# Two residues and one transpose moved in the order of a two-block transformer kernel

**Profiler page.** The page is one execution under the profiler, slowest core; times in us unless marked ns, Lnnn a source line. Parts: engine busy times, 40 slices in busy tenths (PEclk is TensorE's granted clock), DMA queues, the critical chain, the costliest instruction groups (busy, mean ns, idle before and its releaser), DMA issues.

```text
span 750.7 us, 15016 instructions
## 1 busy us (share of the span) xinstructions
PE 742.7 (99%) x6374; PEld 733.2 (98%) x6374; DVE 601.2 (80%) x897; ACT 376.9 (50%) x506; POOL 30.6 (4%) x22
## 2 busy tenths in 40 slices
PE   8999999999999999999999999999999999999998
PEld 8999999999999999999999999999999999999997
DVE  5756889889897788998998788979787886687554
ACT  6558255745676533443434547356556553434330
POOL 0000000004000000000000000201110000000000
PEclk9999999999999999999999999999999999999999
DMA  9844373342843459999987336655344565678511
GB/s 336 319 153 146 110 275 113 113 139 108 309 174 115 169 173 389 334 349 329 335 306 271 138 127 230 224 174 219 103 173 139 205 224 173 224 281 301 201 58 56
DMA packets 24113, 156.07 MB, mean 208 GB/s; under 512 B 3568, under 2 KB 3696, under 8 KB 6000
## 3 DMA queue, kind: packets, MB, share of 16 engines
q1 hardware_dynamic: 24048, 155.13, 57.6%
HBM read 154.07 MB, written 1.05 MB: 207 GB/s over the span
## 4 chain that ended last, share of the span: by engine, by line
PE 95%; DVE 2%; ACT 1%; DMA 1%; issue 1%; DVEq 0%; SPq 0%
PE bank L786 17%; PE bank L787 16%; PE bank L788 16%; PE bank L867 9%; PE bank L870 9%; PE bank L869 9%; PE bank L794 3%; PE bank L796 3%; PE bank L797 3%; PE bank L1272 2%; PE bank L1239 1%; PE bank L1249 1%; PE bank L1169 1%; DMA sb_raw<-in_stream 1%; PE bank L1322 0%
## 5 line engine op out<-in xcount | busy, mean ns | idle before, releaser
L1742 DVE TENSOR_TENSOR sb_lo<-sb_raw,sb_hi 128x2048 fp32r<-128x2048 f32 (+1 forms) x116 | 261.7, 2259 | 74.5 <-ACT sb_hi L1406 74.1
L1406 ACT CAST sb_hi<-sb_raw 128x2048 fp32r<-128x2048 f32 (+1 forms) x116 | 217.8, 1882 | 100.7 <-PE bank L870 49.3
L786 PE MATMUL bank<-sb_u_hi,sb_hi 128*128 128x256 f32 (+2 forms) x696 | 195.4, 281 | 0.0
L787 PE MATMUL bank<-sb_u_lo,sb_hi 128*128 128x256 f32 (+2 forms) x696 | 192.7, 277 | 0.0
L788 PE MATMUL bank<-sb_u_hi,sb_lo 128*128 128x256 f32 (+2 forms) x696 | 192.6, 277 | 0.0
L786 PEld LDWEIGHTS bank<-sb_u_hi,sb_hi 128*128 128x128 f32 (+2 forms) x696 | 129.6, 186 | 3.0 <-issue 2.2
L787 PEld LDWEIGHTS bank<-sb_u_lo,sb_hi 128*128 128x128 f32 (+2 forms) x696 | 129.8, 186 | 0.3
L788 PEld LDWEIGHTS bank<-sb_u_hi,sb_lo 128*128 128x128 f32 (+2 forms) x696 | 129.7, 186 | 0.2
L867 PE MATMUL bank<-sb_hid_hi,sb_hi 128*128 128x256 f32 x432 | 119.3, 276 | 0.0
L870 PE MATMUL bank<-sb_hid_hi,sb_lo 128*128 128x256 f32 x432 | 119.2, 276 | 0.0
L869 PE MATMUL bank<-sb_hid_lo,sb_hi 128*128 128x256 f32 x432 | 119.2, 276 | 0.0
(11 more groups left out here) (368 smaller groups left out, 1330.3 us busy)
## 6 DMA issues: line engine op xcount, KB each, us to landing
sb_raw<-in_stream SPq DMA_DIRECT2D x140, 1024.0 KB, 5.2
sb_raw<-in_stream SPq DMA_DIRECT2D x4, 256.0 KB, 6.6
sb_raw<-in_stream SPq DMA_DIRECT2D x2, 512.0 KB, 8.5
sb_mem_t<-in_mem SPq DMA_DIRECT2D x1, 1024.0 KB, 4.8
out<-sb_h SPq DMA_DIRECT2D x4, 256.0 KB, 2.2
sb_const<-in_constants SPq DMA_DIRECT2D x1, 830.0 KB, 10.8
sb_h<-in_x SPq DMA_DIRECT2D x1, 572.0 KB, 3.6
sb_h<-in_x SPq DMA_DIRECT2D x1, 512.0 KB, 7.0
```

The lines of the kernel that those rows point to most:

```text
L786: nc.tensor.matmul(out, a_hi, b_hi, start=(i == 0), stop=False)
L787: nc.tensor.matmul(out, a_hi, b_lo, start=False, stop=False)
L1406: nc.scalar.copy(place(hi, s)[:, 0:n], x[:, 0:n]).then_inc(sem("hi_ready"), 1)
L1742: tt(place(lo, s)[:, 0:n], x[:, 0:n], f32(place(hi, s)[:, 0:n]), ALU.subtract) \
```

**Old kernel.**

- median of 3 runs: 752.95 us (752.0 to 753.3)
- the profiled execution's own time: 752.5 us
- its span: 750.7 us
- TensorE matmul (PE) busy: 742.7 us, 99%
- VectorE (DVE) busy: 601.2 us, 80%
- ScalarE (ACT) busy: 376.9 us, 50%
- GpSimd (POOL) busy: 30.6 us, 4%
- granted TensorE clock: 1.0 of full speed
- chain that ended last: 95% on PE, 2% on DVE

**Task.**

```python
def _hybrid_mixer(u, ...):
    ...
    merged = (g[:, :, 0] * (o_a.reshape(B, S, BRANCH_WIDTH) @ w_up[0]) +
              g[:, :, 1] * (o_b.reshape(B, S, BRANCH_WIDTH) @ w_up[1]) +
              g[:, :, 2] * (o_c.reshape(B, S, BRANCH_WIDTH) @ w_up[2]))
    return merged @ w_out

def _memory_attention(h, mem, g_q, g_kv, w_q, w_kv, w_o):
    ...
    s = jnp.einsum('bshd,bmhd->bhsm', q, kv[:, :, 0]).astype(jnp.float32) * MEM_HEAD_DIM ** -0.5
    pr = jax.nn.softmax(s, axis=-1)
    o = jnp.einsum('bhsm,bmhd->bshd', pr.astype(h.dtype), kv[:, :, 1])
    return o.reshape(B, S, MEM_HEADS * MEM_HEAD_DIM) @ w_o

def _swiglu(u, w_in, w_out):
    a = u @ w_in
    return (jax.nn.silu(a[..., :D_FF]) * a[..., D_FF:]) @ w_out
```

**Modification.** In the table of steps, the residue of the first output block ("out", 0) moves from before the last two merges of the second branch to a place behind the first merge_sum, and merged_lo of the first sum goes ahead of the second merge of the third branch. In the memory stage the residue of ("ffn_in", 0) moves from before the products to a place behind both turns, where the `split` of ("ffn_in", 1) adds it; the first turn goes between the third and the fourth product.

```diff
     block("up", 2, ahead=False, between=[("merge", 1, 0), ("merge", 1, 1), ("rounds", "out", 0), ("turn_o", 1)])
-    split(where["out", 0])
     add("merge", 1, 2), add("merge", 1, 3)
     block("up", 1, ahead=False)
     rounds(where["out", 1])
-    add("merge", 2, 0), add("merge_sum", 0), add("merge", 2, 1), add("merged_lo", 0)
+    add("merge", 2, 0), add("merge_sum", 0)
+    split(where["out", 0])
+    add("merged_lo", 0), add("merge", 2, 1)
     add("merge", 2, 2), add("merge", 2, 3), add("merge_sum", 1)
     split(where["out", 1])
     add("merged_lo", 1)
...
     for u in range(12, 16):
         add("turn_p", u)
-    split(where["ffn_in", 0])
     add("pv", 12), add("pv", 13)
     add("o_mem", 0)
-    add("pv", 14), add("pv", 15)
+    add("pv", 14)
+    add("turn_mem", 0)
+    add("pv", 15)
     add("o_mem", 1)
-    add("turn_mem", 0), add("turn_mem", 1)
+    add("turn_mem", 1)
     split(where["ffn_in", 1])
     block("mem_o", ahead=False)
```

**Effect.** New time over old: 1.0024, so close to no change.

The changed kernel takes 754.77 us (median of 17 runs, 753.78 to 755.27), the kernel before 752.73 us (17 runs, 752.0 to 754.19). The ratio is 1.0024, 95% interval 1.0018 to 1.0030: slower by 1.4 to 2.3 us. The profiled execution took 753.86 us, 0.9 us under the median of its kernel; its span is 752.1 us. The profiled execution of the kernel before, 752.5 us, lay 0.2 us under its own.

What follows compares the result with a forecast made beforehand. TensorE, busy 99%, was taken to bound the kernel, VectorE mattering only where it delays a TensorE start. Delays of 0.25, 0.3 and 0.3 us, about 0.85 us on 752.95, gave 753.8 us, between 752.7 and 754.9.

Steps and rivals of the forecast that it cites:

- The output stage: First output block: moved residue 2.25 us, less merges 0.65 and 0.55, sum and low part 0.8; some 0.25 us later.
- The turn: Memory stage: the first turn, hidden in a 0.56 us wait before, is paid between the products: 0.3 us.
- The residual chain: First feed-forward block: chain slips 0.9 us more than TensorE, slack 0.54 us, so TensorE waits some 0.3 us more.
- No difference above 0.2%: Whole kernel: about 0.85 us slower, 0.11%; chances 0.76 within 0.2%, 0.16 slower, 0.08 faster.
- Late loads: Rival in the experiments: loads released late by the feed-forward residue cost about 1 us in later stages; no chance given.
- A cost of any changed program: Rival in the experiments: any changed program takes about 1 us more wherever it was changed; no chance given.
- the stated range: Kernel time predicted between 752.7 and 754.9 us, around a forecast of 753.8 us.

**Why the prediction was right in its mechanism and short in its size.**

**The main cause.** The change delays TensorE in three places. At the first output block it waits for VectorE, where the moved residue now stands ahead of the low part that this block needs: 0.30 us. In the memory stage a transpose that was hidden in a wait now stands between two products: 0.26 us at the memory output block. At the first feed-forward block TensorE waits for VectorE's residual chain (the sums that end the memory stage, and the low halves made of them), which the second moved residue holds up: 0.45 us. The sum is 1.01 us in two traces of the changed kernel. Each part was shown alone: with only the output stage changed, the 0.30 us stood in the trace, though the kernel's time, a factor 1.0001 (0.9992 to 1.0009), can't show so little; with only the memory stage changed, 0.64 us stood in the trace, and the kernel took a factor 1.0008 more (0.9999 to 1.0016). The change removes no wait that TensorE had on its path. These 1.01 us are about half of the measured 2.04; the cause of the other half was not found.

**What bounds the kernel** was read rightly: TensorE is busy 99% before and after, and VectorE matters only where it sets a TensorE start.

**The output stage**, the first output block starting late behind the moved residue, was forecast at 0.25 us and cost 0.30. The residue takes 2.2 us between the first sum and its low part. Most of it comes back: the merge ahead of them starts 0.57 us earlier against the up-projection, the sum and low part take 0.89 and 0.68 us instead of 1.14 and 1.02, and one merge moved behind, which gives 0.76 us from start to start. The gain of the two operations came from GpSimd, as forecast: its first two additions took 4.61 us while VectorE ran the residue, 2.55 us without it, and so were over sooner. The Trainium skill, page SBUF — State Buffer, section Who interferes with whom, says that a VectorE instruction with two SBUF inputs contends with a GpSimd one that reads SBUF, by an exclusive lock; the trace agrees, with these 4.61 and 2.55 us. That the sum came so near is in part luck: the two operations gave back 0.59 us where 0.8 was counted, and the merge gave more than the 0.65 counted for it.

**The turn**, the first transpose put between two products, was forecast at 0.3 us and cost 0.26; it holds TensorE for 0.27 us there. With the turn moved but not the residue, TensorE waited 0.43 us for the first output tile as well and the output block came 0.82 us later, where about 0.9 was expected.

**The residual chain**, the wait at the first feed-forward block, is the term of the sum that was mis-sized: "some 0.3 us" forecast, 0.36 by its own terms, 0.45 measured. The chain slipped less than forecast, 0.73 us more than TensorE against 0.9. But the slack, the 0.54 us that TensorE came later than the low half it needed, was counted up to the end of that half, as if TensorE could start at once. In both traces of the changed kernel it starts 0.19 us after that end (240.57 to 240.76 in one), and its first matmul steps by 0.20 us instead of 0.12: 0.73 - 0.54 + 0.19 + 0.08 = 0.46.

**"No difference above 0.2%"** missed narrowly: the measured 2.04 us are 0.24%, with an interval from 0.18 to 0.30. The three delays explain 1.01 us of them. A second timing of the same kernel gave a factor 1.0018 (1.0010 to 1.0027), 0.75 to 2.0 us, which holds 1.01; the first interval, 1.4 to 2.3 us, does not. Two explanations for the rest fell. Late loads would have cost time after the memory stage, and with only that stage changed the trace has 0.04 us there. A cost of any changed program, about 1 us wherever it is changed, would have shown with the output stage alone, which took a factor 1.0001 (0.9992 to 1.0009). The rest, 0.4 to 1.3 us by the first interval, stays open. A small part of it can be read from the traces: matmuls follow each other at two paces, about 113 and 118 ns, and where VectorE sets the next start, the faster one gains nothing. The unchanged memory stage came to its feed-forward block 0.20 us sooner at the faster pace (with only the output stage changed); in the changed kernel TensorE waited 0.42 us there at the faster pace and 0.21 at the slower, and the block came no sooner. So, as an estimate from these rows, the change costs 1.2 us rather than 1.0 against an execution of the kernel before that has the faster pace there. The changed kernel's two traces are no slower in pace than those before, but both are of executions 0.7 to 0.9 us under the median; whether the others ran more often at the slower pace needs many traces of each kernel and was not tried.

The time fell into the stated range by luck: the range was wide, and it was laid around 752.95 us, a median of three runs that the 17 runs put at 752.73. On that base the same range would have ended at 754.7 us, below the measured 754.77.

**What to carry to other kernels.**

Before taking work out of an engine's way, look at what ends the wait there: an engine that idles anyway for TensorE gains nothing (the merge that came 0.57 us forward then waited 0.68 us for TensorE), and the work that leaves an idle place needs another one, here a place directly ahead of the next chain. A transpose that hides in a wait should stay in it; between two products this one cost its issue time, 0.27 us. When counting slack up to a TensorE start, take off the hand-over and the restart, here 0.19 and 0.08 us at the feed-forward block; the hand-over was 0.10 us at the first output block.

**What the runs showed of the hardware.**

The spacing of the same 128x128 by 256 matmuls had two values within one program, about 113 and 118 ns at a granted clock of 1.0. Long stretches, often a whole stage, kept one of them, and executions of the unchanged kernel differed in which: its output stage ran at 118 ns in one trace and 113 ns in another, 0.54 us apart by the start of the memory products. The Trainium skill, page TensorE: Matmul & The Clock Gate, section Back-to-back issue gap, gives N / 2.4 + 2.5 ns for an isolated warm gap, an estimate of 109 ns for 256 columns; the measured 113 and 118 ns, of a stream of matmuls, stand above it.
